# A hybrid attention and long-convolution layer: output gate kept token-major, and a forward transform split into high parts and remainders

## The edit

The groups of g become two groups of 8 units, multiplied and laid out like mg: `g` has tokens on the partitions. ScalarE evacuates them with two plain copies per group, and VectorE's add goes away. `osum` on VectorE multiplies by the norm factor and the gate in one `scalar_tensor_tensor` per tile. The norm weight is applied when the transposed output is written, now by ScalarE. The forward transform takes three `float32r` matmuls instead of one fp32 matmul, which needs high part and remainder of both `ut` and `fwd`: ScalarE makes the high parts, VectorE the remainders, in `uturn`. The counts of evacuations that others wait for change accordingly.

```diff
-        g = at("g", O_M + 40 * KB, [P, 8, SEQ])
+        g = at("g", O_M + 40 * KB, [P, 2, 2, 512])
...
-        GROUPS = ([("q", i, 4) for i in range(2)] + [("g", i, 4) for i in range(4)]
+        GROUPS = ([("q", i, 4) for i in range(2)] + [("g", i, 8) for i in range(2)]
...
-        STEPS += [("osum", 0, 79, "ad"), ("oturn", 0, 83, "pd"), ("uturn", 0, 86, "pa")]
+        STEPS += [("osum", 0, 79, "ad"), ("oturn", 0, 83, "pa"), ("uturn", 0, 86, "pad")]
...
 # weight_load: w_in columns of a g unit
-            if kind in ("q", "g", "zh"):     # 4 row blocks x 256 columns
+            if kind in ("g", "mg"):          # 2 row blocks x 512 columns
...
 # ScalarE, evac
+                elif kind == "g":
+                    act.wait_ge(x_sem["p"], upto(STEPS, "p", stepno("ctxs")))
+                    for t in range(2):
+                        ins = nc.scalar.activation(g[:, i, t, :], bank(b + t), ACT.Copy)
+                    ins.then_inc(ev_act, 1)
...
 # ScalarE, steps
+                elif name == "oturn":
+                    for e in range(2):
+                        ins = nc.scalar.activation(o4[:, :, e, :], p4[:, :, e, :], ACT.Identity,
+                                                   scale=col2[:, G_NORM + e:G_NORM + e + 1])
                 elif name == "uturn":
-                    nc.scalar.activation(ut[:].rearrange("p a n -> p (a n)"), bank(0, 4), ACT.Copy
+                    nc.scalar.activation(fwd_h[:], fwd, ACT.Copy)
+                    nc.scalar.activation(ut_h[:].rearrange("p a n -> p (a n)"), bank(0, 4), ACT.Copy
...
 # VectorE, evac
-                elif kind == "g":
-                    dve.wait_ge(x_sem["p"], upto(STEPS, "p", stepno("ctxs")))
-                    V.tensor_tensor(g[:, 2 * i:2 * i + 2], halves(b, 0), evc[:], ADD
...
 # VectorE, steps
                 elif name == "osum":
                     link(V.reciprocal(so[:, 1], so[:, 1]))
+                    dve.wait_ge(g_silu, 2)
                     for t in range(2):
                         for h in range(HEADS):
-                            ins = V.tensor_scalar(otok[:, t, h, :], otok[:, t, h, :],
-                                                  so[:, 1, t, h:h + 1], None, MUL)
+                            ins = V.scalar_tensor_tensor(
+                                otok[:, t, h, :], otok[:, t, h, :], so[:, 1, t, h:h + 1],
+                                g[:, h // 2, t, DV * (h % 2):DV * (h % 2 + 1)], MUL, MUL)
-                elif name == "oturn":
-                    dve.wait_ge(g_silu, 2)
-                    for e in range(2):
-                        ins = V.scalar_tensor_tensor(o4[:, :, e, :], p4[:, :, e, :],
-                                                     col2[:, G_NORM + e:G_NORM + e + 1],
-                                                     g4[:, :, e, :], MUL, MUL)
+                elif name == "uturn":
+                    V.tensor_tensor(fwd_l[:], fwd, fwd_h[:].bitcast(f32), SUB)
+                    V.tensor_tensor(ut_l[:].rearrange("p a n -> p (a n)"), bank(0, 4),
+                                    ut_h[:].rearrange("p a n -> p (a n)").bitcast(f32), SUB
...
 # TensorE, unit
-                if kind in ("q", "g", "zh"):
+                if kind in ("q", "zh"):
-                elif kind == "mg":
+                elif kind in ("g", "mg"):
...
 # TensorE, dft
-                            ins = mm(bank(2 * e + ri), fwd[:, e, ri, :],
-                                     ut[:, e, 512 * i:512 * (i + 1)], start=True, stop=True)
+                            mm(b, fwd_h[:, e, ri, :], ut_h[:, e, cols], start=True, stop=False)
+                            mm(b, fwd_h[:, e, ri, :], ut_l[:, e, cols], start=False, stop=False)
+                            ins = mm(b, fwd_l[:, e, ri, :], ut_h[:, e, cols], start=False, stop=True)
```

More of the change, by code:

```diff
@@ L143, in layer @@
         x0 = at("x0", O_M + 20 * KB, [P, 8, SEQ])
-        ut = at("ut", O_RC + 16 * KB, [P, 2, HY])
+        ut_h = at("ut_h", O_RC + 16 * KB, [P, 2, HY], f32r)
+        ut_l = at("ut_l", O_RC + 4 * KB, [P, 2, HY], f32r)
+        fwd_h = at("fwd_h", O_M + 36 * KB, [P, 2, 2, P], f32r)
+        fwd_l = at("fwd_l", O_M + 38 * KB, [P, 2, 2, P], f32r)
         yhy = at("yhy", O_M + 40 * KB, [P, 8, SEQ])
@@ L271, in summed @@
         def summed(n):
-            return sum(kind != "mg" for kind, _, _ in GROUPS[:n + 1])
+            return sum(kind not in ("g", "mg") for kind, _, _ in GROUPS[:n + 1])
         def last_unit(n):
@@ L436, in unit_source @@
                 return w3[:, 2 * q:2 * q + 2, C_K + 512 * i:C_K + 512 * (i + 1)], 2
-            if kind in ("q", "g", "zh"):
-                c0 = {"q": C_Q, "g": C_G, "zh": C_ZH}[kind] + 256 * i
+            if kind in ("q", "zh"):
+                c0 = {"q": C_Q, "zh": C_ZH}[kind] + 256 * i
                 return w3[:, 4 * q:4 * q + 4, c0:c0 + 256], 4
-            if kind == "mg":
-                return w3[:, 2 * q:2 * q + 2, C_MG + 512 * i:C_MG + 512 * (i + 1)], 2
+            if kind in ("g", "mg"):
+                c0 = {"g": C_G, "mg": C_MG}[kind] + 512 * i
+                return w3[:, 2 * q:2 * q + 2, c0:c0 + 512], 2
             if kind == "p":
@@ L867, in step @@
                                          scale=1.0 / DV).then_inc(done, 1)
+                elif name == "oturn":
+                    o4 = ot[:].rearrange("p (h e) n -> p h e n", e=2)
+                    p4 = bank(0, 4).rearrange("p (h e n) -> p h e n", e=2, n=SEQ)
+                    for e in range(2):
+                        ins = nc.scalar.activation(o4[:, :, e, :], p4[:, :, e, :], ACT.Identity,
+                                                   scale=col2[:, G_NORM + e:G_NORM + e + 1])
+                    ins.then_inc(done, 1)
                 elif name == "dft":
@@ L891, in _ @@
                     if done == 77:
-                        act.wait_ge(ev_dve, N_GRP["g"][-1] + 1)
-                    part = g[:, 4 * (done - 77):4 * (done - 77) + 4]
+                        act.wait_ge(ev_act, N_GRP["g"][-1] + 1)
+                    part = g[:, done - 77]
                     nc.scalar.activation(part, part, ACT.Silu).then_inc(g_silu, 1)
@@ L1259, in evac @@
                                     None, MUL).then_inc(ev_dve, 1)
-                elif kind == "g":
-                    dve.wait_ge(x_sem["p"], upto(STEPS, "p", stepno("ctxs")))
-                    V.tensor_tensor(g[:, 2 * i:2 * i + 2], halves(b, 0), evc[:], ADD
-                                    ).then_inc(ev_dve, 1)
                 elif kind == "zh":
@@ L1387, in step @@
                     link(V.reciprocal(so[:, 1], so[:, 1]))
+                    dve.wait_ge(g_silu, 2)
                     for t in range(2):
                         for h in range(HEADS):
-                            ins = V.tensor_scalar(otok[:, t, h, :], otok[:, t, h, :],
-                                                  so[:, 1, t, h:h + 1], None, MUL)
+                            ins = V.scalar_tensor_tensor(
+                                otok[:, t, h, :], otok[:, t, h, :], so[:, 1, t, h:h + 1],
+                                g[:, h // 2, t, DV * (h % 2):DV * (h % 2 + 1)], MUL, MUL)
                     ins.then_inc(done, 1)
-                elif name == "oturn":
-                    dve.wait_ge(g_silu, 2)
-                    o4 = ot[:].rearrange("p (h e) n -> p h e n", e=2)
-                    g4 = g[:].rearrange("p (h e) n -> p h e n", e=2)
-                    p4 = bank(0, 4).rearrange("p (h e n) -> p h e n", e=2, n=SEQ)
-                    for e in range(2):
-                        ins = V.scalar_tensor_tensor(o4[:, :, e, :], p4[:, :, e, :],
-                                                     col2[:, G_NORM + e:G_NORM + e + 1],
-                                                     g4[:, :, e, :], MUL, MUL)
-                    ins.then_inc(done, 1)
+                elif name == "uturn":
+                    V.tensor_tensor(fwd_l[:], fwd, fwd_h[:].bitcast(f32), SUB)
+                    V.tensor_tensor(ut_l[:].rearrange("p a n -> p (a n)"), bank(0, 4),
+                                    ut_h[:].rearrange("p a n -> p (a n)").bitcast(f32), SUB
+                                    ).then_inc(done, 1)
                 elif name == "dft":
@@ L1440, in step @@
                 elif name == "idft":
-                    dve.wait_ge(ev_dve, N_GRP["zh"][-1] + 1)
+                    dve.wait_ge(ev_dve, summed(N_GRP["zh"][-1]))
                     pairs = lambda a: a.rearrange("p (n e) -> p n e", e=2)
@@ L1470, in _ @@
                         merged(UNITS[done][0])
-                    elif UNITS[done][1] != "mg":
+                    elif UNITS[done][1] not in ("g", "mg"):
                         evac(UNITS[done][0])
@@ L1974, in step @@
                 elif name == "uturn":
-                    pe.wait_ge(ev_dve, N_GRP["zh"][7] + 1)
+                    pe.wait_ge(ev_dve, summed(N_GRP["zh"][7]))
                     for t in range(2):
@@ L1982, in step @@
                         for ri in range(2):
```

(6 more changed lines are left out.)

## What the kernel has to compute

```python
hx = rmsnorm(x) * (1 + sc1) + sh1
z = hx @ w_in                                  # q, k, v, lr, g, zh, mg
o = rmsnorm(gla_forward + gla_backward, gla_norm)      # 4 heads of 256 columns
o = o * silu(g)
x0, x1, v = split(short_conv3(zh))
u = v * x1
y = irfft(rfft(u, 2L) * rfft(k_full, 2L))[:L] + u * skip
y_hy = y * x0
merged = sigmoid(mg_a) * (o @ p_gla) + sigmoid(mg_b) * (y_hy @ p_hy)
x = x + g1 * rmsnorm(merged @ w_out)
x = x + g2 * rmsnorm((silu(h2 @ w_gate) * (h2 @ w_up)) @ w_down)
```

## Where the time went without the edit

| | |
|---|---|
| median of three runs | 1593.08 us |
| the profiled execution's own time | 1592.77 us |
| its span | 1591.0 us |
| TensorE matmul busy | 1568.1 us, 99% |
| weight load into TensorE | 1280.4 us, 80% |
| VectorE busy | 1079.0 us, 68% |
| ScalarE busy | 721.8 us, 45% |
| granted TensorE clock | 0.998 of full speed over the span |
| chain that ended last | TensorE 92%, VectorE 4% |

### One profiled run, no edit

How to read it: one execution, slowest core, us unless ns; L and a number is a source line. 1 busy time by engine, 2 the same in 40 slices (tenths; PEclk the granted TensorE clock), 3 DMA queues, 4 the chain that set the end, 5 groups by cost and what they waited for, 6 DMA issues and landing times.

```text
span 1591.0 us, 21665 instructions
## 1 busy us (share of the span) xinstructions
PE 1568.1 (99%) x8149; PEld 1280.4 (80%) x8149; DVE 1079.0 (68%) x1281; ACT 721.8 (45%) x868; POOL 81.3 (5%) x157
## 2 busy tenths in 40 slices
PE   6999999999999999999999999999999999999997
PEld 4656678888887888888887888888888888888886
DVE  4667786888889777667768666666665555545546
ACT  5433246644544344444356444444444444444444
POOL 0011120000000001000100000000000000000000
PEclk9999999999999999999999999999999999999999
DMA  9999986766767779866967777777776665655663
GB/s 342 319 325 357 322 270 222 235 202 194 230 200 229 239 222 317 292 216 220 325 234 251 233 237 232 240 233 240 229 236 194 186 187 188 213 193 193 192 193 120
DMA packets 240206, 377.71 MB, mean 237 GB/s; under 512 B 14177, under 2 KB 174284, under 8 KB 238604
## 3 DMA queue, kind: packets, MB, share of 16 engines
q1 hardware_dynamic: 218432, 297.57, 59.0%
q0 software_dynamic: 20816, 78.91, 14.6%
q10 hardware_dynamic: 892, 0.35, 0.1%
HBM read 372.59 MB, written 4.19 MB: 237 GB/s over the span
## 4 chain that ended last, share of the span: by engine, by line
PE 92%; DVE 4%; DMA 2%; ACT 1%; issue 1%; ACTq 0%; DVEq 0%; SPq 0%
PE ps L1797 27%; PE ps L1812 15%; PE ps L1814 14%; PE ps L1813 14%; PE ps L1804 13%; PE ps L1729 2%; DVE lo L1204 1%; DMA raw<-in_w_in 1%; DMA cp<-k_pack 0%; PE ps L1965 0%; PE ps L1719 0%; PE ps L1776 0%; PE ps L1991 0%; PE ps L1918 0%; PE ps L1950 0%
## 5 line engine op out<-in xcount | busy, mean ns | idle before, releaser
L1560 DVE TENSOR_TENSOR lo<-raw,hi 128x1024 fp32r<-128x1024 f32 x252 | 308.2, 1224 | 252.6 <-ACT hi L966 252.4
L1797 PE MATMUL ps<-hx,hi 128*128 128x512 f32 x1392 | 437.4, 396 | 0.5 <-DVE hx L1553 0.5
L966 ACT ACTIVATE hi<-raw 128x1024 fp32r<-128x1024 f32 x252 | 267.1, 1061 | 339.8 <-PE ps L1804 226.7
L687 ACT ACTIVATE hi<-raw 128x1024 fp32r<-128x1024 f32 x224 | 236.8, 1060 | 315.3 <-PE ps L1814 192.7
L1204 DVE TENSOR_TENSOR lo<-raw,hi 128x1024 fp32r<-128x1024 f32 x224 | 270.3, 1220 | 93.9 <-ACT hi L687 93.6
L1804 PEld LDWEIGHTS ps<-hx,lo 128*128 128x128 f32 x1408 | 264.5, 188 | 62.5
L1804 PE MATMUL ps<-hx,lo 128*128 128x256 f32 x1408 | 276.7, 278 | 0.0
L1797 PEld LDWEIGHTS ps<-hx,hi 128*128 128x128 f32 x1392 | 212.0, 189 | 0.7 <-issue 0.6
L1812 PE MATMUL ps<-hi,hxc 128*128 128x512 f32 x448 | 183.3, 409 | 1.8 <-DVE hxc L1175 0.9
L1797 PE MATMUL ps<-hxc,hi 128*128 128x512 f32 x576 | 183.3, 400 | 0.0
L1814 PE MATMUL ps<-hi,hxc 128*128 128x512 f32 x448 | 174.9, 390 | 0.0
(11 more groups left out here) (364 smaller groups left out, 1737.1 us busy)
## 6 DMA issues: line engine op xcount, KB each, us to landing
raw<-in_w_in SPq DMA_DIRECT2D x160, 512.0 KB, 4.7
a2raw<-in_w_ada POOLq DMA_DIRECT2D x100, 512.0 KB, 5.3
raw<-in_ffn_gate SPq DMA_DIRECT2D x88, 512.0 KB, 4.6
raw<-in_ffn_up SPq DMA_DIRECT2D x88, 512.0 KB, 4.6
raw<-in_ffn_down SPq DMA_DIRECT2D x88, 512.0 KB, 4.6
ada_raw<-in_w_ada SPq DMA_DIRECT2D x64, 512.0 KB, 9.7
raw<-in_w_out SPq DMA_DIRECT2D x32, 512.0 KB, 5.3
a2k<-in_w_ada POOLq DMA_DIRECT2D x28, 512.0 KB, 6.4
```

The lines of the kernel that those rows point to most:

```text
L687: nc.scalar.activation(high_of(uu), raw[:, slot_of(uu), :], ACT.Copy).then_inc(hi_done, 1)
L966: nc.scalar.activation(hi[:, slot, :], raw[:, uu % RING, :], ACT.Copy).then_inc(hi_done, 1)
L1560: V.tensor_tensor(lo[:, uu % RING, :], raw[:, uu % RING, :], hi[:, uu % 4, :].bitcast(f32), SUB).then_inc(lo_done, 1)
L1797: mm(bank(b + t), (hi[:, uu % 4, :] if w_h is None else w_h)[:, c0:c0 + P], feat[:, k, :], start=first, stop=False)
```

## A guess before measuring

TensorE, busy for 99% of the span, was taken as the bound, so only its own work or waits count. +1.02 + 2.38 - 0.68 - 0.5 = +2.2 us gave 1595.3 us, range 1590.6 to 1597.4.

## On the chip

Change in run time: +0.20%.

The changed kernel took 1596.49 us in the median of 16 runs, the kernel before, on the same chip, 1593.19: ratio 1.0020, 95% interval 1.0013 to 1.0027, so +2.1 to +4.3 us. The forecast was 1595.3 within 1590.6 to 1597.4, "no change, on the slow side".

What follows compares the result with a forecast made beforehand.

Steps and rivals of the forecast that it cites:

- three tight places: Units 83 and 101 and step kstate, where VectorE delivers just before TensorE starts; margins 0.05, 0.05 and 0.22 us.
- list of new waits: TensorE's expected new waits: about 1.0 us near unit 83, 1.7 at units 99 to 101, some 0.5 at kstate.
- g units: TensorE's sixteen g units, spaced 2.72 for 2.78 us, gain 1.0 without waits; kstate leaves -0.5, ends 0 and -1.0.
- likeliest case: All terms together, +2.2 us to 1595.3; own range 1594.4 to 1596.3, chance 0.72.
- osum: VectorE's eight gating instructions take 3.21 us for 2.19, delaying unit 83 and everything behind: +1.02.
- uturn: ScalarE's added rounding and VectorE's two remainders delay unit 90's remainder and so unit 101: +2.38 us.
- oturn: Writing the transposed output moves from VectorE to ScalarE, about 2.0 us (2.4 with scale reads), hidden: cost 0.
- The transforms: TensorE's two forward transforms take 2.75 us each for 3.43; first gain waited away at unit 101, second -0.68.
- Rival A: VectorE's additions are absorbed and only TensorE's work counts: gain 2.4 us, 1590.7; chance 0.12.
- Rival B: A transfer wait of VectorE ahead of unit 120's remainder doubles: 3.0 us more, total +5.2, 1598.3; chance 0.07.
- Rival C: TensorE gains nothing: g units stay at 2.78 us and transforms as long as before; +3.40, 1596.5; chance 0.09.

Runs made afterwards that it cites:

- transform_only: Kernel before with only the transform half of the change, the gate as before; 1594.28 us against 1593.24 for the kernel before, ratio 1.0003.
- acc_early: Changed kernel with two VectorE accumulations moved from units 91 and 96 to 88 and 89; 1593.60 us against 1593.24 for the kernel before, ratio 1.0004.
- osum_acc_evac_2: As osum_acc_evac, with VectorE's accumulations of units 99, 102 and 105 at 102, 104 and 106; 1590.19 us against 1593.52 for the kernel before, ratio 0.9978.
- osum_acc_evac: Changed kernel, osum one unit later, accumulations of units 91, 96 at 88, 89, ScalarE's first g evacuation two units later; 1591.57 us against 1593.24 before, ratio 0.9987.
- osum_one_later: Changed kernel with step osum due one unit later (80 for 79), behind unit 83's remainder in VectorE's list; 1595.11 us against 1593.24 before, ratio 1.0011.

## Review

### Why the prediction was right, and where it was off

**The mechanism and its place.** The forecast read three tight places off the timelines: unit 83, unit 101 and `kstate`. The new waits stand at these, and at one place more: the first transform now waits 0.67 for `ksum`, which the forecast's list of new waits left out. It costs nothing further, since unit 101 starts at VectorE's pace in any case; that the omitted wait had no price was luck. The one at units 99 to 101 is 2.07 in all (0.60 + 1.47) for about 1.7 named, that at `kstate` 0.34 for some 0.5. A place was left out as well: the earlier trace rows was read as one near stall, but the same view has the 0.3 at `ctxw`, and that is where the estimate for the g units went wrong. The likeliest case's own range, 1594.4 to 1596.3, is a little wider than the terms named for it: they give 1594.8 to 1596.1.

**osum.** Forecast +1.02, measured 1.07 (eight in 3.26 for eight in 2.19). The row of line 1445 priced it, 0.05 too low. The estimate from the Trainium skill (page VectorE: DVE Perf Modes, section Mode 2×_2P — use both read ports for one tensor), by which the second tensor costs the rate of two elements per cycle, was 1.07. The trace, at 1.07, agrees. Moving the step by one unit took the wait away.

**uturn.** Forecast +2.38, measured 2.45 by transform_only (3.28 - 0.83 in the full change). In transform_only `fwd_h` holds ScalarE 0.54 (446.38 to 446.92) for 0.5 taken, and VectorE starts 0.11 after ScalarE's copy has ended (446.92 + 1.86 = 448.78, then 448.89), for which the forecast had put nothing. acc_early shows that the term is one of order, not of resource.

**oturn.** Forecast 0. ScalarE's two instructions take 2.12 together, in the range named; the cut of unit 87 starts at 440.51, eight us ahead of its use. No run shows a cost.

**The transforms.** Forecast 0 for the first and -0.68 for the second. The first takes 466.28 - 463.43 = 2.85 with its restart (the slower first matmul after a wait), for 3.43 before, and gives nothing; the second gives 3.27 - 2.55 = 0.72. In osum_acc_evac_2, where nothing waits at 101, both count: TensorE is 1.06 early at unit 91 and 1.71 at unit 98.

**The g units: the step that failed.** Forecast -0.5, measured -0.25. The forecast had TensorE 0.5 early at the end of unit 39, and so the chain to `la_l` standing still. TensorE was 0.33 early: unit 40 starts at 282.55, less the 1.61 of the ruler 280.94, for 281.27 before. The first two g units had gained nothing, for behind unit 33 `ctxw` waits for `lac_l` in both kernels. TensorE's timeline of the kernel before, then of the changed one:

```profile
253.54 0.50 PE L1904 MATMUL ps<-lac_h,tri_r 128*128 128x512 f32 x1 [0.28 <-DVE lac_l L1347]
...
256.39 0.62 PE L1797 MATMUL ps<-hxc,hi 128*128 128x512 f32 x2
```

```profile
255.15 0.50 PE L1914 MATMUL ps<-lac_h,tri_r 128*128 128x512 f32 x1 [0.35 <-DVE lac_l L1360]
...
258.01 0.39 PE L1822 MATMUL ps<-hi,hxc 128*128 128x512 f32 x1
```

Unit 34 starts at 258.01 - 1.61 = 256.40, for 256.39. So ScalarE's copies start 0.33 earlier, at 282.75 - 1.61 = 281.14 for 281.47 in the earlier trace rows, in both kernels 0.20 behind the start of unit 40. They could not have started much sooner: ScalarE was cutting unit 42 until 0.16 before the release there, and until 0.06 before it here. The two copies hold ScalarE 0.48 longer than the one (1.10 from 282.75 to 283.85, for 0.62), so the table load behind them comes 0.15 later than before (283.85 - 1.61 = 282.24 for 282.09), and with it `la_l`:

```profile
291.63 2.28 DVE L1360 TENSOR_TENSOR la_l<-la,la_h 128x2048 fp32r<-128x2048 f32 x1
```

```profile
293.97 0.50 PE L1935 MATMUL ps<-la_h,tri_r 128*128 128x512 f32 x1 [0.34 <-DVE la_l L1360]
```

It ends at 293.91 - 1.61 = 292.30, for 292.15. TensorE starts `kstate` at 292.36, only 0.06 earlier than before, and its eight matmuls take 1.98 for 1.84, most of it the restart. With that the whole gain of the first twelve units is gone: TensorE starts unit 44 at +0.07. osum_acc_evac confirms the part of `kstate` by giving 0.71 back; no run removed the wait at `ctxw`.

**Sum.** -0.25 + 1.07 + 2.45 - 0.72 = +2.55, for +2.2 forecast, and most of the 0.3 between them is the g units' term. The two medians moved by 3.3 and 2.2; scatter ahead of unit 32 can account for the difference between these, and its cause stays open. They stand on both sides of the 3.2 us that were named as the least a measurement of the total can tell. Rival A (the cover holds) fell with both halves run alone. Rival B did not show: the remainder of unit 120 is late by no more than TensorE in the changed kernel. Rival C fell: the trace has the g units 2.72 apart, and the transform is shorter.

### What to carry to other kernels

An engine that is busy for 68% can still be the one that decides, in the stretch where its in-order list has no idle time; compare, item by item, when it delivers and when the bottleneck engine takes, and price an edit at the next item with a margin near zero. Work added ahead of a saturated stretch arrives there undiminished, and work taken off the bottleneck ahead of that item is waited away. The same work placed in the engine's last idle time before the stretch costs nothing: four moves in the order turned +2.55 us into -2.90, with no operation added or removed. About 0.6 of that was lost time of the kernel before, which the moves took away too. And read a view of waits to its last line: the one that the forecast passed over was in the stage that it was pricing.

### What the runs showed of the hardware that was not expected

- TensorE resumes with a cost of its own: the first matmul after a wait takes 0.50 us, not 0.39, and the next starts 0.33 us after it (463.43 to 463.76), where the one behind follows at 0.24. So in these traces a late start costs TensorE 0.1 us on top of its lateness, also where the view shows no idle time. In the kernel before, unit 83 has no bracket, but its first pair takes 0.73 for 0.63; in osum_one_later, where its remainder comes early, TensorE starts unit 83 at -0.22 and unit 84 at -0.32. The margin of 0.05 there was no slack at all, but the time from release to start. At unit 101 the bracket of 0.21 stands for 0.48 lost, as osum_acc_evac_2 shows.
- The same instructions ahead of unit 32 took from 0.0 to about 4 us longer than in the kernel before's trace, with the granted clock at 0.998 or 0.999 in each. The stages behind repeated to 0.05 us. Comparing two kernels behind a common point of the trace resolved 0.1 us, where 11 to 16 runs left an interval of 2 to 3 us on the total.
